# Order of the early loads in a fused decoder block: GLA gate halves before key halves

**Profiler page.** One profiled execution on the slowest core, in us unless ns is written; L12 is line 12 of the kernel. 1 busy time (PEld: TensorE's weight loads), 2 busy tenths in 40 slices (PEclk: granted clock), 3 DMA queues, 4 the chain that ended last, 5 costly groups with the idle time before them and its releaser, 6 DMA issues. The chain is left out here.

```text
span 715.9 us, 11384 instructions; the slowest of 8 cores (705.0 to 715.9 us)
## 1 busy us (share of the span) xinstructions
PE 687.1 (96%) x5027; PEld 585.2 (82%) x5027; DVE 283.5 (40%) x345; ACT 207.5 (29%) x322; POOL 201.2 (28%) x140
## 2 busy tenths in 40 slices
PE   6799999999999999999999989989999999999976
PEld 6799999899999999999999988824666767753343
DVE  4773353354235433542354866393433000021101
ACT  5332322222222222222222633116644231111010
POOL 3333533542454245434542542010090000000000
PEclk7799999999999999999999999999999999999988
DMA  8135944843552144214321423465991999799992
GB/s 257 53 108 130 224 121 99 268 136 103 160 176 76 45 108 142 60 45 131 120 60 45 133 86 106 164 209 203 317 336 33 321 301 322 265 320 320 336 345 111
DMA packets 24505, 123.44 MB, mean 172 GB/s; under 512 B 2864, under 2 KB 5680, under 8 KB 19976
## 3 DMA queue, kind: packets, MB, share of 16 engines
q1 hardware_dynamic: 23344, 121.14, 52.9%
q10 hardware_dynamic: 1112, 1.57, 0.7%
HBM read 122.42 MB, written 0.28 MB: 171 GB/s over the span
## 5 line engine op out<-in xcount | busy, mean ns | idle before, releaser
L416 POOL TENSOR_TENSOR wl<-raw,wh 128x1024 fp32r<-128x1024 f32 (+2 forms) x96 | 175.4, 1830 | 261.3 <-ACT wh L474 261.3
L752 PE MATMUL pb<-xh,wh 128*128 128x264 f32 x784 | 164.0, 291 | 9.0 <-DVE xl L1200 6.8
L752 PE MATMUL pb<-xl,wh 128*128 128x264 f32 x784 | 162.2, 289 | 0.0
L752 PE MATMUL pb<-xh,wl 128*128 128x264 f32 x784 | 161.7, 288 | 0.0
L474 ACT ACTIVATE wh<-raw 128x1024 fp32r<-128x1024 f32 (+2 forms) x97 | 80.6, 831 | 257.4 <-PE pb L752 233.4
L752 PEld LDWEIGHTS pb<-xh,wh 128*128 128x128 f32 x784 | 124.5, 192 | 11.9 <-issue 5.9
L752 PEld LDWEIGHTS pb<-xl,wh 128*128 128x128 f32 x784 | 124.0, 192 | 0.0
L752 PEld LDWEIGHTS pb<-xh,wl 128*128 128x128 f32 x784 | 123.6, 192 | 0.0
L752 PE MATMUL pb<-ah,wh 128*128 128x264 f32 x352 | 71.9, 285 | 0.0
L752 PE MATMUL pb<-ah,wl 128*128 128x264 f32 x352 | 71.6, 285 | 0.0
L752 PE MATMUL pb<-al,wh 128*128 128x264 f32 x352 | 71.6, 285 | 0.0
(11 more groups left out here) (253 smaller groups left out, 623.9 us busy)
## 6 DMA issues: line engine op xcount, KB each, us to landing
ring<-in_w_own SPq DMA_DIRECT2D x19, 2048.0 KB, 13.5
raw<-in_w_up SPq DMA_DIRECT2D x44, 512.0 KB, 4.0
ring<-in_w_own SPq DMA_DIRECT2D x20, 512.0 KB, 5.5
raw<-in_w_down SPq DMA_DIRECT2D x32, 256.0 KB, 2.7
late_gla<-in_w_own SPq DMA_DIRECT2D x3, 2048.0 KB, 16.1
late_bias<-in_w_own SPq DMA_DIRECT2D x3, 2048.0 KB, 18.6
late_rows<-in_w_own SPq DMA_DIRECT2D x3, 2048.0 KB, 18.0
ring<-in_w_own SPq DMA_DIRECT2D x4, 1536.0 KB, 22.8
```

The source lines that it names most:

```text
L416: pool.tensor_tensor(wl[:, g % SPLIT, 0:cols], raw[:, g % RAW, 0:cols], f(wh[:, g % SPLIT, 0:cols]), ALU.subtract).then_inc(s["w_lo"], 1)
L752: mm = pe.matmul(pb[:, b + i, 0:HALF], w, x[:, k, i * HALF:(i + 1) * HALF], start=k == 0 and n == 0, stop=k == kts - 1 and n == 2)
```

**Old kernel.**

| | us |
|---|---|
| median of 3 runs (lowest, highest) | 717.0 (716.8, 717.34) |
| the profiled execution's own time | 717.7 |
| its span, slowest core (core 2) | 715.9 |
| its span, fastest core (core 4) | 705.0 |
| TensorE busy in the span | 687.1 (96%) |
| VectorE, ScalarE, GpSimd busy | 283.5, 207.5, 201.2 |
| DMA moved | 123.44 MB, mean 172 GB/s |

**Computes.**

```python
u = rmsnorm(h, norm_mix)
(gq, gk, gv, gr, glr, dq, dk_, dv_, iq, ik, iw, ga, gb) = split_in(u @ w_in)
y_a = gla_mixer(gq, gk, gv, gr, glr, ...)          # chunked gated linear attention, 4 heads, times silu(gr)
y_b = dsa_mixer(dq, dk_, dv_, iq, ik, iw, rel_bias)  # indexer scores, top 128 keys, attention, 8 heads
merged = sigmoid(ga) * (y_a @ w_up_a) + sigmoid(gb) * (y_b @ w_up_b)
h = h + merged @ w_out
```

**Change tried.** The list is given in another order: both halves of `gr` stand ahead of both halves of `wk`.

```diff
 FF_CHUNKS = ((0, 512), (512, 512), (1024, 384))
-LOADS = (["iq", "gq", "dq0", "dq1", "wk0", "wk1", "gr0", "gr1", "ga0", "ga1", "gb0", "gb1", "gv0", "gv1",
+LOADS = (["iq", "gq", "dq0", "dq1", "gr0", "gr1", "wk0", "wk1", "ga0", "ga1", "gb0", "gb1", "gv0", "gv1",
           "ua0", "ua1", "dv0", "dv1", "ub0", "ub1", "wo0", "wo1"]
```

**After the run.** About level: a run takes 0.24% less time than it did.

The changed kernel took 715.4 us (median of 9 runs, 714.92 to 716.43), the kernel before 717.0 (9 runs): a ratio of 0.9976, 95% interval 0.9964 to 0.9987, or 1.7 us less (1.6 between the medians). On a second chip the ratio was 0.9978 (0.9967 to 0.9989). That is faster, by a little over what the measurement can tell. On the last of the four chips of this study cores 0 to 3 ran at a lower granted clock in nearly all runs, so that the changed kernel has no ratio there and only its cores 4 to 7 are compared.

A forecast was written before the change was run, and what follows sets the result against it. TensorE bounds the kernel; on core 2 a 2.45 us wait for gr1 plus 1.70 us of lower clock, 4.15, goes (core 6: 2.19). Span 711.8, execution 713.6 us; range 712.2 to 716.8.

The forecast's parts named there:

- the chance of 0.80: Whole kernel: chance given to a time faster by over 0.2%, below 715.6 us.
- `gr0` early is worth nothing, `gr1` is what was late: Gate products: gr0 was never waited for; TensorE idled 2.45 us on core 2 for gr1, issued at 469.13.
- `gr1` lands in time, `wk0`, `wk1` and `ga0` to `gv0` stay covered: Load queue: gr1 lands by 455.3, some 22 us ahead; wk0 has 15 us to spare, wk1 6.6; ga0 to gv0 cause no wait.
- the step: From the transposes of dqtok to the first key query: 4.1 us on every core, against 8.29 on core 2 before.
- `wk1` late: Fifth key query: the gap moves to wk1 and costs more, 1.25 to 3.35 us slower; chance 0.06.
- the sum's second term: Product with gr1, core 2: 5.35 us falls to 3.65 as the lower clock goes with the gap, 1.70 us gained.
- this end: Time if the median runs had only a gap and no half clock: 717.0 - 2.3 = 714.7 us.
- Against the median: Unprofiled median 717.0, profiled execution 717.7: ends 712.85 with half clock, 714.7 with only a gap; 713.6 taken.
- The gain reaches the end: Last stage: TensorE's own steps release the loads from dv0 on, so the whole 4.15 us comes through.
- The comparison of cores 2 and 4: Last stage: core 4, 8 us ahead of core 2 at the issue of dv1, ends 10.9 us ahead.
- The distance from `dv1` to the end: Sign: from the issue of dv1 to the end there are still 162 to 165 us.

The follow-up runs named there:

- e1: Kernel before with load order gr0, wk0, wk1, gr1: gr0 early, gr1 issued as before; ratio 1.0011 to the kernel before, median 715.42 us (second chip).
- e2: Kernel before with load order wk0, gr0, gr1, wk1: gr0 not early, gr1 issued near 452 us; ratio 0.9974 to the kernel before, median 713.32 us (second chip).
- e7: Changed kernel with the product with gb1 moved to right behind gb0, to release the dv loads sooner; ratio 1.0007 to the kernel before.
- e4: Changed kernel with extra matmuls, 13.7 us of work, right behind the product with gr1; ratio 1.0171 to the kernel before.
- e5: Changed kernel with dv0, not dv1, in the buffer that comes free near 539 us; ratio to the kernel before 0.9969 (third chip), 0.9994 (fourth).

**Why the prediction was right, and where a term was mis-sized.**

The way it goes was right, and the measured 715.4 us lies in the range, 1.8 above the 713.6 forecast. The gain of 1.7 us is half of the forecast 3.4. Part of it was luck: the chance of 0.80 was given to a time below 715.6, and 715.4 is just under it.

- *`gr0` early is worth nothing, `gr1` is what was late*: shown by e1 and e2.
- *`gr1` lands in time, `wk0`, `wk1` and `ga0` to `gv0` stay covered*: right. No core of the changed kernel's traces waits at a key query, and the step is 4.07 us (4.1 forecast) on all cores but cores 0 to 3 of the fourth chip, where the product runs at the lower clock without a gap and the step is 4.93.
- *`wk1` late* (the slower rival): didn't come. With `ga0` and `ga1` behind it, it was there when wanted.
- *The step that was mis-sized is the sum's second term, "what I see as its follower", the 1.70 us of half clock*, and with it the choice of core 2 to stand for all. The half clock was real on core 2, but of the 16 cores in the traces of before and e1 it is on that one only. Gaps of 2.19 and 2.55 us had none, and in e7 one and the same gap of 2.12 us lost clock on four cores and none on four. So the length of such a gap doesn't tell whether the clock goes; the sum took a chance for a certainty. The slowest core of e1 lost 6.10 - 4.07 = 2.03 us, not 4.15. I had this end in hand (2.3 us less than the median, 714.7) and took the other because the profiled core showed it.
- *Against the median*: the 0.7 us between the profiled execution and the median were a hint that the median runs had less to lose. I named the hint, took the whole 1.70 us all the same, and should have gone to 714.7. That is still 0.7 us under the result.
- *The rest*: the gap at the slowest core is about 2.0 us, and the slowest cores' mean fell by 1.8 (second chip) and 1.9 us (cores 4 to 7 of the fourth), the mean core's by 1.1 and 0.9 of about 1.2 to 1.4. So a tenth to a third of it goes missing in the last step, with errors as large as that.
- *The gain reaches the end*: right in the main. The comparison of cores 2 and 4 that I gave for it was weak: the last step alone differs by up to 2.9 us between the cores of that trace (75.3 to 78.2), more than the gain that was to be found. The distance from `dv1` to the end, which I had named as a sign, went from a mean of 163.1 to 163.9 us in the traces of the first chip and from 162.8 (e1) to 162.3 in those of the second. What carries the step is e4, for a delay; the backlog that begins near 616 us at a moment of TensorE, and not one that was there before 551 us, is read from the stretches and fits e5 and e7.

**What to carry to other kernels.**

When a wait for a load is found, look in the queue for what that load itself was waiting for; the place in the list that counts is the one that frees its slot, and it can be that of a neighbour of the load that the change names. Price a wait over all cores and more than one execution: the slowest core of one profile shows the largest of a scattered cost, above all where a clock loss hangs on it. Before moving a product to free a buffer sooner, ask which wait it had been covering: `gb1` hid 2.1 us, and moving it cost 2.4.

**What the runs showed of the hardware.**

The inserted matmuls of e4 all wrote the same 64 partitions of PSUM; the kernel's own alternate between the two halves. The rows of e4, core 0:

```profile
474.42 3.65 PE L774 MATMUL pb<-ring,u 128*64 128x512 f32 x16
477.91 13.47 PE L904 MATMUL pb<-u 128*64 128x512 f32 x31
```

Each call shows as two entries. Alternating, 16 entries take 3.5 us, 0.22 us each (start to start of the next group, 477.91 - 474.42); on one half, 31 take 13.5 us, 0.43 each, at a full granted clock in both. Products with 64 columns of weights ran at twice the rate when they took turns between the two halves. The inserted matmuls differ in two more ways, they read `u` in place of `ring` and overwrite their result each time, and no run separates these.

The core that is later in its pair waited longer for the same load in eight pairs of eight, and in three of four with `ga0` held back. And a gap of 2.12 us, the same on eight cores, was followed by the lower clock on four of them.
